# Matmuls with an unread result in part one of a hybrid decoder layer

## The edit

A helper issues `n` matmuls of the identity with a constant tile into `mix.acc`; nothing reads the result. It is called at six places of part one: twice in the delta rule's start (3 matmuls of 512 columns each), in front of the first expansion of attention (7), in front of the wait for the rotated queries and keys of the second and the third tile (3 and 7), and once at the end of each of the 16 head units (1 matmul of 256 columns).

```diff
+def keep_awake(pe, cst, mix, n, width=512):
+
+    for _ in range(n):
+        pe.matmul(mix.acc[:, 0:width], cst["ident"][:], cst["levels"][:].rearrange("p l i -> p (l i)")[:, 0:width],
+                  start=True, stop=True, skip_group_check=True)
...
                 pe.matmul(bank[0:2 * 8, 4, 0:TP], norm_sum[:, c, :], sq[:, c % 2, :], start=(c == 0), stop=(c == 7)
                           ).then_inc(s["normsum"], 1)
+            if part == 0:
+                keep_awake(pe, cst, mix, 3)
             pe.wait_ge(s["inverted"], 1)
...
             pe.wait_ge(s["ones_s"], 1)
             pe.wait_ge(s["qk_scaled"], 8)
+            if part == 0:
+                keep_awake(pe, cst, mix, 3)
             pe.wait_ge(s["g_s"], 1)
...
                 n, j = SIZE[tiles[jj]], tiles[jj]
+                if part == 0 and jj == 0:
+                    keep_awake(pe, cst, mix, 7)
                 pe.wait_ge(s["cn_s"], 2 * jj + 2)
...
                 lo = 1 if j == 0 else 0
+                if part == 0 and jj:
+                    keep_awake(pe, cst, mix, (3, 7)[jj - 1])
                 pe.wait_ge(s["rope_s"], ropes[jj])
...
                 mix.pe(pe, n - n // 2)
+                if part == 0:
+                    keep_awake(pe, cst, mix, 1, 256)
```

## The program it belongs to

```python
y_gdn = gdn_mixer(qkv_raw, z, b, a, conv_w[l], a_log[l], dt_bias[l], gdn_norm[l])
y_mla = mla_mixer(cq, ckv, kpe, q_a_norm[l], kv_a_norm[l], w_uq[l], w_ukv[l], q_norm[l], k_norm[l], pos)
h = h + jnp.concatenate([y_gdn, y_mla], axis=-1) @ w_out[l]
h = h + peer(rms_norm(h, ffn_norm[l]), w_pq[l], sub_keys[l], expert_u[l], expert_v[l])

def block(i):                      # attention, one block of 128 queries
    s = jnp.einsum('bqhd,bkhd->bhqk', qb, k).astype(jnp.float32) * scale
    s = jnp.where(kpos[None, :] <= qpos[:, None], s, -jnp.inf)
    p = jax.nn.softmax(s, axis=-1).astype(v.dtype)
    return jnp.einsum('bhqk,bkhd->bqhd', p, v)
```

## Where the time went without the edit

| | before |
|---|---|
| time, median of 3 (us) | 2166.26 (2165.37 to 2169.97) |
| profiled execution: its own time, its span (us) | 2166.16, 2164.3 |
| mean granted TensorE clock | 0.862 |
| TensorE busy | 1638.8 us, 76% |
| VectorE busy | 1310.0 us, 61% |
| ScalarE busy | 576.2 us, 27% |
| bytes moved by DMA | 596.22 MB, 275 GB/s over the span |

### One profiled run, no edit

The page is one execution under the profiler, slowest core; times in us unless marked ns, Lnnn a source line. Parts: engine busy times, 40 slices in busy tenths (PEclk is TensorE's granted clock), DMA queues, the critical chain, the costliest instruction groups (busy, mean ns, idle before and its releaser), DMA issues. The chain is left out here.

```text
span 2164.3 us, 20085 instructions
## 1 busy us (share of the span) xinstructions
PE 1638.8 (76%) x6211; PEld 1008.6 (47%) x6211; DVE 1310.0 (61%) x2892; ACT 576.2 (27%) x1532; POOL 659.1 (30%) x531
## 2 busy tenths in 40 slices
PE   7878857897567866868478879955577787787877
PEld 6668735675225643757245556522233333333323
DVE  4246643128995857988677455898455554555553
ACT  2212232112233624233357322321111111111111
POOL 0000000003242434334334332323445554455550
PEclk9959975798798987989768889977799999999998
DMA  4200000236787968667579789975799999999996
GB/s 164 74 1 1 1 30 0 91 134 276 304 342 323 375 262 344 229 268 292 206 275 331 303 358 359 339 309 225 316 420 420 421 420 420 421 420 421 420 420 283
DMA packets 88204, 596.22 MB, mean 275 GB/s; under 512 B 11268, under 2 KB 14468, under 8 KB 16952
## 3 DMA queue, kind: packets, MB, share of 16 engines
q0 software_dynamic: 73728, 536.90, 61.8%
q1 hardware_dynamic: 13240, 57.46, 7.3%
q10 hardware_dynamic: 1152, 0.81, 0.1%
HBM read 593.04 MB, written 2.10 MB: 275 GB/s over the span
## 5 line engine op out<-in xcount | busy, mean ns | idle before, releaser
L196 POOL DMA_INDIRECT ring<-in_expert_uv,idx x272 | 357.9, 1316 | 1162.7 <-DVE gates L1400 507.6
L1655 PE MATMUL acc<-big_ring,big_diag 128*128 128x512 f32 x960 | 472.8, 651 | 142.6 <-ACT big_diag L1642 142.6
L283 PE MATMUL acc<-ring,diag 128*128 128x512 f32 x784 | 395.8, 655 | 109.7 <-ACT diag L266 87.3
L1619 DVE CUSTOM_DVE_ANT_0 big_ring<-big_ring,y 128x1024 f32<-128x1024 f32 x240 | 293.9, 1226 | 279.1 <-DMA big_ring<-in_expert_uv,stage 279.1
L1655 PEld LDWEIGHTS acc<-big_ring,big_diag 128*128 128x128 f32 x960 | 194.2, 208 | 421.3 <-issue 230.2
L1600 POOL DMA_INDIRECT big_ring<-in_expert_uv,stage x240 | 295.4, 1231 | 279.8 <-PE acc L1655 237.7
L235 DVE CUSTOM_DVE_ANT_0 ring<-ring,y 128x1024 f32<-128x1024 f32 x272 | 322.4, 1222 | 55.3 <-DMA ring<-in_expert_uv,idx 53.7
L283 PEld LDWEIGHTS acc<-ring,diag 128*128 128x128 f32 x784 | 158.2, 211 | 305.3 <-issue 304.3
L1638 ACT ACTIVATE big_acts<-big_dots 128x4 f32<-128x4 f32 x60 | 12.3, 205 | 502.2 <-DVE big_dots L1619 502.2
L1454 PE MATMUL key_banks<-xnT,w_blocks 128*128 128x256 f32 x512 | 119.5, 388 | 1.6 <-DVE xnT L1498 1.6
L257 ACT ACTIVATE acts<-dots 128x2 f32<-128x2 f32 x136 | 27.4, 202 | 325.2 <-DVE dots L235 286.7
(11 more groups left out here) (284 smaller groups left out, 1972.3 us busy)
## 6 DMA issues: line engine op xcount, KB each, us to landing
w_blocks<-in_w_in SPq DMA_DIRECT2D x18, 1024.0 KB, 6.6
w_blocks<-in_w_pq SPq DMA_DIRECT2D x16, 1024.0 KB, 5.9
w_blocks<-in_w_out SPq DMA_DIRECT2D x8, 1024.0 KB, 7.1
ring<-in_expert_uv,idx POOLq DMA_INDIRECT x272, 8.7
big_ring<-in_expert_uv,stage POOLq DMA_INDIRECT x240, 27.4
h<-in_x SPq DMA_DIRECT2D x4, 512.0 KB, 5.9
keysT<-in_keysT SPq DMA_DIRECT2D x2, 1024.0 KB, 4.8
out<-h SPq DMA_DIRECT2D x4, 512.0 KB, 3.1
```

The source lines that it names most:

```text
L196: pool.indirect_dma_start(self.ring[:, k, :], None, self.uv, row).then_inc(self.full[k], 16)
L283: mm = pe.matmul(self.acc[:, a * 512:(a + 1) * 512], self.diag[:, m % DRING, :], self.ring[:, k, D + a * 512:D + (a + 1) * 512], start=ins ...
L1619: dve.tensor_tensor_reduce(out=ring[:, k, 0:D], in0=ring[:, k, 0:D], in1=xn[:, tt, :], scale=1.0, scalar=0.0, op0=ALU.mult, op1=ALU.add, a ...
L1655: mm = pe.matmul(acc[:, n * 512:(n + 1) * 512], diag[:, k, :], ring[:, k, D + n * 512:D + (n + 1) * 512], start=False, stop=False, skip_gr ...
```

## Expected

TensorE at half clock was taken to bound the 16 head units. Savings of 19 us there, about 3 in the delta rule's spreading and 3 to 4 in attention sum to about 26, giving 2141 us, range 2130 to 2174.

## Timing with the edit

Change in run time: +0.3%.

| | before | after |
|---|---|---|
| time, median of 12 each (us) | 2165.47 (2162.95 to 2169.97) | 2172.97 (2170.10 to 2178.18) |
| profiled execution, span (us) | 2164.3 | 2170.4 |
| mean granted TensorE clock | 0.862 | 0.867 |
| TensorE busy (us), passes | 1638.8, 6211 | 1666.9, 6289 |

The kernel became slower: the ratio is 1.003, 95% interval 1.0021 to 1.004, which is 4.5 to 8.7 us. The 39 added matmuls are the 78 additional passes; they and the change of clock add 28.1 us of TensorE's busy time.

The account below looks back on a forecast made before the run.

Parts of the forecast that it names:

- a gain or loss in part one moves the whole kernel: Part one, before any expert row is fetched: time won or lost moves the remainder of the kernel nearly one for one.
- the matmuls placed in long waits bring 6 to 7 us: Delta rule and attention: fillers in waits save about 3 us in spreading matmuls, another 3 to 4 in expansions and turnings.
- 3 us less had been forecast: Delta rule: fillers bring the 7.62 us of spreading matmuls near what VectorE allows, about 3 us less.
- the clock, if it had fallen, would come back within a few units thanks to the added 256 columns: 16 head units: if the clock falls just ahead of them, the added 256 columns raise it within a few units.
- the forecast of 19 us: 16 head units: at full clock they take 46 us instead of 65.1, 19 us less.
- unbroken work grows with the added matmul while the wait doesn't: Head units: each unit's unbroken work grows while its wait doesn't, so the clock should rise within a few units.
- the clock comes back within about 3 us of unbroken work: Outside the head units: the clock returns within about 3 us of unbroken work, as in the stretch from 294 us.
- the clock had fallen in the 9.84 us wait for the rotated queries and keys: Ahead of the head units: the clock fell in this 9.84 us wait, and the units never win it back.
- units at full clock would take 46 us: 16 head units at full clock: 26.7 us of work, 11.7 of waits and 7.5 of new matmuls, 46 us.
- The way to the other side: Head units stay at half clock: 12.8 us paid against some 6 won, about 2173 us; chance of slower 0.26.

## Review

### Why the prediction was wrong

**Main cause of the measured outcome.** In the 16 head units of part one TensorE runs at half clock, 0.50, and is the engine that bounds them. The change puts a 256-column matmul with an unread result into each of them, which neither wins nor holds the clock. So each is paid in full at half clock: a unit with one tile of keys went from 3.29 to 4.14 us, one with two from 4.46 to 5.31, and all 16 from 62.8 to 76.2 us. With the units' matmuls alone the kernel took 2180.39 us against 2166.82 (+13.6); with all the others alone it took 2160.07 (-6.8); together the change measured +7.5.

**That a gain or loss in part one moves the whole kernel.** Right. The prediction argued it from the nearly idle DMA engines there. Counted from the delta rule's first matmul, the first gather started 6.6 us later after the change, and the kernel took 7.5 us more. In six variants of the change both moved the same way. The gather moved by -9.8 us and the time by -6.8 with no added matmul in the units, +11.4 and +13.6 with those of the units alone, +1.5 and +5.4 with 512 columns in each unit, +3.1 and +4.1 with 1024. With the clock brought up by 1024 columns in each of the first two units it was +6.5 and +7.9 with 256 columns in the others, -3.3 and -5.3 with none. That is one for one within 4 us, with the gather read from one profile and the time from the median; what makes the rest wasn't tried.

**That the matmuls placed in long waits bring 6 to 7 us.** Right: with them alone the kernel took 6.8 us less (4.6 to 10.4 by the interval). How it is made up is known less well. In the two profiles, the stretch from the delta rule's first matmul to the first score took 5.7 us less. The spreading matmuls went from 7.62 to 4.38 us, where 3 us less had been forecast, and the first expansion's matmuls from 3.19 to 1.89. But in the run without any of these fillers (the units' matmuls alone) the same stretch was already 2.3 us shorter than before, and the spreading took 6.16 us. So up to 2 us of the 5.7 are scatter, and that the delta rule's part came out at the forecast 3 us is partly luck.

**That the clock, if it had fallen, would come back within a few units thanks to the added 256 columns.** This is the step that failed, and it carried the forecast of 19 us. The units even began at full clock (1.00 at 328.4 to 331 us), and it fell inside the first and stayed at 0.50. The argument had been that unbroken work grows with the added matmul while the wait doesn't. That is so, but it brought no rise: units with two tiles of keys had 5.31 - 0.62 = 4.7 us of unbroken work each, and stayed at 0.50. With 512 columns the clock fell in the first unit and rose only in the ninth; with 1024 it rose in the second. Brought up by 1024 columns in each of two units and followed by 256 columns, it fell again about 2 us after the start of the first of them.

Two premises of that step don't hold in the trace of before. The first was that the clock comes back within about 3 us of unbroken work. That was read from one stretch. Behind a wait of 3.51 us in the delta rule, TensorE worked without a break from 230.85 us and the clock rose at about 235.3, after 4.4 us:

```profile
231.00:234.00 3.00, 3.00 (x15) 3.00 (x16) 3.00 (x6) 0.00 (x0) 0.00 (x0) 0.50 0.03 5
234.00:237.00 3.00, 3.00 (x22) 3.00 (x22) 2.29 (x4) 0.79 (x2) 0.00 (x0) 0.79 0.01 3
```

The second was that the clock had fallen in the 9.84 us wait for the rotated queries and keys. It had fallen ahead of that wait, at about 320.6 us, during the turnings of the tile before:

```profile
318.00:321.00 3.00, 1.52 (x10) 1.25 (x11) 2.23 (x7) 2.13 (x3) 0.00 (x0) 0.94 0.00 0
321.00:324.00 3.00, 1.49 (x7) 1.01 (x5) 2.26 (x4) 0.00 (x0) 0.00 (x0) 0.50 0.00 0
```

What the clock needs in order to rise or to stay stays open. Ahead of the units it rose at the end of 3.65 us of unbroken turnings, and in the units 4.7 us with a wait of 0.62 us on either side brought nothing.

**That units at full clock would take 46 us.** Not reached by any run, so it isn't shown. Single units bear the terms out: with the clock brought up first, a one-tile unit with its 256-column matmul took 345.27 - 342.72 = 2.55 us at full clock. With 512 columns in every unit, a two-tile unit took 3.63 once the clock was up, from which 0.47 comes off for 256: 3.16. Eight of each make an estimate of 46 us. (The forecast's sum had taken 65.1 us for the units, a window that reaches some 2 us past their end.) No amount of filler tried reaches that: 1024 columns, which held the clock from the second unit on, gave 70.9 us, more than the 62.8 of the units left at half clock. One amount wasn't tried: 1024 columns in the first two units, to bring the clock up, and 512 in the others. By the durations measured that would be an estimate of 12.3 + 6 x 3.0 + 8 x 3.6 = 59 us, against 62.1 with none. It supposes that 512 columns hold the clock in one-tile units too, which no run shows; in two-tile units they did.

**The way to the other side.** The prediction named it as the rival, units at half clock and 0.8 us for each extra matmul, 12.8 us against 6 won, 2173 us. Measured were 13.4 against 5.7 and 2172.97 us. The mechanism was the right one, but the agreement to 0.1 us is luck. A unit's extra matmul cost 0.85 us and not 0.8: that price came from the first expansion, at whose end the clock was already rising (0.55 over the stretch). A slower kernel had been given a chance of 0.26, too little by what the trace of before showed. The warning in it: its two-tile units had 4.46 - 0.62 = 3.8 us of unbroken work each at half clock, with a wait of 0.62 us between, and never rose. With the added matmul the one-tile units, which come first, had 4.14 - 0.51 = 3.6 us, less than that.

The Trainium skill, in "TensorE: Matmul & The Clock Gate", Part 1, states that the clock gate has only two settings, half and full (1.2 and 2.4 GHz). The traces agree: long stretches read 0.50 or 1.00, and a value between, such as 0.65, stands where the clock changed within the window. The same page, under "Why this matters for your kernels", warns of idle gaps between bursts. In the run with the clock brought up first and 256 columns after it, the clock fell among the units with no such gap: the waits ahead of the fall were 0.51 us each. To avoid long gaps wasn't enough here.

### What to carry to other kernels

A matmul with an unread result is free only where TensorE waits anyhow; there 23 of them won 6.8 us, as more of the work behind the waits ran at full clock. Placed in a loop that TensorE bounds, it is paid at once, and at half clock nearly twice (1.02 us from the start of a 256-column one to the next matmul, against 0.54 at full), so it must be shown that the clock changes before it may be counted on. Test the clock first, by the granted clock in windows over the loop: here 256 columns a unit did nothing, 512 brought it back only in the ninth unit, and 1024 cost more than the clock gave. So keep the fillers in the long waits, and leave the loop alone unless a run shows that the clock's gain exceeds their price.

### What was not expected of the hardware

- TensorE's busy share was no guide to its clock. Stretches at 0.50 were busy for 62.44 of 71 us (88%), stretches at 1.00 for 19.67 of 24 us (82%).
- The clock fell with TensorE in short, regular waits of 0.51 us and busy 1.99 of 2 us in the stretch just ahead of the fall.
- The start of the delta rule's first matmul, ahead of every edit, lay between 95.31 and 99.24 us in the eight profiles. A difference of 2 to 4 us between absolute start times of two profiles can thus lie ahead of the change. Durations from a common point are better, but not exact either: from there to the first score it took 239.3 us before and 237.0 in a run with nothing added on that stretch.
